# One-core hybrid encoder step: a new order of VectorE, ScalarE and SyncE work in the HGRN2 heads and in the latent attention

## The diff under test

In the first stage the products of gates and queries (`queries_late` and `queries_rest`, with the product by the chunk decay) become one block, `queries`, which DVE runs ahead of `sample_states(0)` in every head that projects. In the last such head the low parts of row 0 and of the first group move to either side of `gated("OT0", 0)`, and the high part of row 1 moves to the end of ACT's body. In the attention DVE takes the transposed weights out (`turned`) ahead of the weight splits, and of the first sample keys' low part in the last pair; the last unit's scaling is divided between POOL and ACT; the first sample keys are loaded one group of values earlier, the first cache later, the queries earlier.

```diff
@@ -772,8 +772,6 @@
                         high_o(0)
                 if gla:
                     copy_o("O1", 1, h)
-                    if isinstance(h, int) and h == AH - 1:
-                        high_row(1)
                     if not proj:
                         high_row(6)
                         high_o(1)
@@ -801,6 +799,8 @@
                             xp, xs = chunks(qex)
                             for at, x, w in ((slice(0, NCH), xp, CH), (slice(NCH, NCH + NSEQ), xs, SLEN)):
                                 nc.scalar.copy(decays[odd][:, at].rearrange("p (c o) -> p c o", o=1), x[:, :, w - 1:w]).then_inc(decay_done, 1)
+                    if isinstance(h, int) and h == AH - 1:
+                        high_row(1)
             heads(act, body)
 
         @block.gpsimd
@@ -971,16 +971,16 @@
                         last = nc.vector.scalar_tensor_tensor(out=sts[:, i], in0=sts[:, i], scalar=decays[1 - odd][:, NCH + i:NCH + i + 1], in1=bank(f"SS{n}")[:, j * P:(j + 1) * P], op0=ALU.mult, op1=ALU.add)
                     last.then_inc(out_of[f"SS{n}"], 1)
 
-                def queries_late():
+                def queries():
+                    (q0, q1), (qq0, qq1) = halves(qex), halves(qq)
                     dve.wait_ge(gates[3], h + 1)
                     dve.wait_ge(q_out, h + 1)
                     dve.wait_ge(decay_done, h * 2 + 2)
-                    nc.vector.tensor_tensor(q_late[:], halves(qex)[1], halves(qq)[1], ALU.mult).then_inc(late_done, 1)
-
-                def queries_rest():
-                    q0, qq0 = halves(qex)[0], halves(qq)[0]
+                    nc.vector.tensor_tensor(q_late[:], q1, qq1, ALU.mult).then_inc(late_done, 1)
                     nc.vector.tensor_tensor(q0, q0, qq0, ALU.mult)
                     nc.vector.tensor_tensor(qex[:, SEQ:T], qex[:, SEQ:T], qq[:, SEQ:T], ALU.mult)
+                    dve.wait_ge(late_done, h + 1)
+                    nc.vector.tensor_tensor(q1, q_late[:], chunk_decay(0, odd), ALU.mult).then_inc(operand[3], 1)
 
                 def gates_out():
                     dve.wait_ge(g_step, h)
@@ -1035,7 +1035,11 @@
                     last.then_inc(b_step, 1)
                     if gla:
                         states(1)
+                        if isinstance(h, int) and h == AH - 1:
+                            low_row(0)
                         gated("OT0", 0)
+                        if isinstance(h, int) and h == AH - 1:
+                            low_o(0)
                 else:
                     keys(1)
                     normed(0)
@@ -1052,30 +1056,20 @@
                         low_o(1)
                 if proj and not (isinstance(h, int) and h == AH - 1):
                     low(h + 1, 1 - odd, 0)
-                elif proj:
-                    low_row(0)
-                    low_o(0)
+                if proj:
+                    queries()
                 if gla:
                     sample_states(0)
                     if isinstance(h, int) and h == AH - 1:
                         low_row(1)
-                    if proj:
-                        queries_late()
                     gated("OT1", 1)
                     square(2)
-                    if proj:
-                        queries_rest()
-                    else:
+                    if not proj:
                         low_o(2)
                     normed(2)
                     sample_states(1)
                     gated("SOT", 2)
-                elif proj:
-                    queries_late()
-                    queries_rest()
                 if proj:
-                    dve.wait_ge(late_done, h + 1)
-                    nc.vector.tensor_tensor(halves(qex)[1], q_late[:], chunk_decay(0, odd), ALU.mult).then_inc(operand[3], 1)
                     dve.wait_ge(gates[2], h + 1)
                     nc.vector.tensor_tensor(qin[:], qin[:], qq[:], ALU.mult).then_inc(operand[2], 1)
                 else:
@@ -1817,7 +1811,7 @@
     rsum = big.take("h_rsum", [PB, 1])
     bank = k.bank
     names = ("uq_loaded ukv_loaded ukt_loaded wh_ready wl_ready table_loaded proj_done proj_high proj_out rope_cos rope_moved rope_sin rope_sum rq_high rq_out s_done masked max_done "
-             "exp_done inv_done scale_go p_ready t_done t_high t_out pv_done o_out ql_stored qr_stored qs_ready").split()
+             "exp_done inv_done scale_go p_ready t_done t_high t_out pv_done o_out ql_stored qr_stored qs_ready p_last").split()
     S = {n: m.sem("h_" + n) for n in names}
     gate_loaded = [m.sem(f"h_gate_loaded{i}") for i in range(2)]
     last_gates_loaded = m.sem("h_last_gates_loaded")
@@ -1926,9 +1920,12 @@
                 sp.dma_start(rows("scratch_og", pr, e)[:, GQ * qg:GQ * qg + GQ], gate_of(g, last)).then_inc(og_stored[g % 2], 16)
                 if g + 2 < (NG - 2 if last else NG):
                     load_gate(pr, g + 2, False)
+                if last and g == 0:
+                    sp.wait_ge(S["proj_out"], pr * NP + STEP["QB2"] + 1)
+                    k.samples.load_first_keys(sp)
+                if last and g == 2:
+                    k.samples.load_first_cache(sp)
                 if g == (1 if last else 2):
-                    if last:
-                        k.samples.load_first_cache(sp)
                     sp.wait_ge(S["proj_out"], pr * NP + NP)
                     if not last:
                         load_ukt(pr + 1)
@@ -1936,12 +1933,10 @@
                     sp.dma_start(d["scratch_qr"][bass.ds(pr, 1)].rearrange("o p t -> p (o t)"), flat(qr[0:RD])).then_inc(S["qr_stored"], 16)
                     if last:
                         load_last_gates()
-                        k.samples.load_first_keys(sp)
+                        sp.wait_ge(S["ql_stored"], 16 * PAIRS)
+                        sp.wait_ge(S["qr_stored"], 16 * PAIRS)
+                        k.samples.load_queries(sp)
                 if last and g == 3:
-
-                    sp.wait_ge(S["ql_stored"], 16 * PAIRS)
-                    sp.wait_ge(S["qr_stored"], 16 * PAIRS)
-                    k.samples.load_queries(sp)
                     k.samples.load_second_keys(sp)
 
         pairs(sp, body)
@@ -1952,7 +1947,8 @@
             for u in range(UNITS):
                 pool.wait_ge(S["inv_done"], pr * UNITS + u + 1)
                 pool.sem_inc(S["scale_go"], 1)
-                nc.gpsimd.tensor_scalar(weights_of(u), weights_of(u), rsum[:, u % PB], None, ALU.mult).then_inc(S["p_ready"], 1)
+                x = p[:, u % PB, 0:BANK] if last and u == UNITS - 1 else weights_of(u)
+                nc.gpsimd.tensor_scalar(x, x, rsum[:, u % PB], None, ALU.mult).then_inc(S["p_ready"], 1)
                 if last and u == 6:
 
                     pool.wait_ge(S["proj_out"], PAIRS * NP - 1)
@@ -2041,12 +2037,16 @@
                 mm = nc.tensor.matmul(out, rq[:, e, q], k.kr_h[:, kc], start=False, stop=True)
             mm.then_inc(S["s_done"], 1)
 
-        def turn(pr, u):
+        def turn(pr, u, last):
             e, qb, g = place_of(u)
-            pe.wait_ge(S["p_ready"], pr * UNITS + u + 1)
+            halved = last and u == UNITS - 1
+            if not halved:
+                pe.wait_ge(S["p_ready"], pr * UNITS + u + 1)
             for i, (uu, place, w) in enumerate(TSTEPS):
                 if uu != u:
                     continue
+                if halved:
+                    pe.wait_ge(*((S["p_ready"], PAIRS * UNITS) if place else (S["p_last"], 1)))
                 if i >= TB:
                     pe.wait_ge(S["t_out"], pr * len(TSTEPS) + i - TB + 1)
                 else:
@@ -2099,7 +2099,7 @@
                     scores(pr, u + 3)
                 if u >= 4 and u % 4 < 2 and u not in VALUES_FIRST:
                     values(pr, u // 4 * 2 - 2 + u % 2, first)
-                turn(pr, u)
+                turn(pr, u, last)
             values(pr, NG - 2, first)
             if not last:
                 proj(pr + 1, "R2", False)
@@ -2215,6 +2215,10 @@
                         split_high(act, pr + 1, i)
                 if u % 2 and u + 3 < UNITS:
                     exp(pr, u + 3)
+                if last and u == UNITS - 2:
+                    x = p[:, (UNITS - 1) % PB, BANK:SEQ]
+                    act.wait_ge(S["inv_done"], PAIRS * UNITS)
+                    nc.scalar.activation(x, x, ACT.Identity, scale=rsum[:, (UNITS - 1) % PB]).then_inc(S["p_last"], 1)
                 turned(pr, u)
                 if u % 2 == 0:
                     beside(u + 1)
@@ -2364,15 +2368,15 @@
                     largest(pr, u + 3)
                 if u >= 4 and u % 4 < 2 and u not in VALUES_FIRST:
                     gated(pr, u // 4 * 2 - 2 + u % 2, last)
+                if u == UNITS - 1 and not last:
+                    sines(pr + 1, 0)
+                    gated(pr, NG - 2, last)
+                turned(pr, u)
                 if u in SPLITS and not last:
                     for i in SPLITS[u]:
                         split_low(dve, pr + 1, i)
```

(8 more changed lines are left out.)

## The program it belongs to

```python
def gla_chunked(q, k, v, log_f, s0, chunk):            # per head, layer A
    b = jnp.cumsum(log_f, axis=2)                      # within a chunk
    q_in = q * jnp.exp(b - b_mid)
    k_in = k * jnp.exp(b_mid - b)
    scores = jnp.where(causal, jnp.einsum('bnlhk,bnshk->bnhls', q_in, k_in), 0.0)
    o_intra = jnp.einsum('bnhls,bnshv->bnlhv', scores, v)
    chunk_state = jnp.einsum('bnshk,bnshv->bnhkv', k * jnp.exp(b_last[:, :, None] - b), v)
    # scan over chunks: s = exp(b_last) * s + chunk_state
    o_inter = jnp.einsum('bnlhk,bnhkv->bnlhv', q * jnp.exp(b), s_prev)
    return o_intra + o_inter, s_final
...
def latent_attend(q_lat, q_rope, c, kr, w_uv, mask):   # layer B
    s = (jnp.einsum('bqhk,bsk->bhqs', q_lat, c)
         + jnp.einsum('bqhr,bsr->bhqs', q_rope, kr)) * ATTN_SCALE
    p = jax.nn.softmax(jnp.where(mask, s, NEG_INF), axis=-1)
    return jnp.einsum('bqhk,khv->bqhv', jnp.einsum('bhqs,bsk->bqhk', p, c), w_uv)
...
x = layer_norm(ALPHA * x + out, ln_g, ln_b)            # after each layer
```

## Baseline

| quantity | value |
|---|---|
| median of 3 runs | 1891.45 us (1890.91 to 1892.0) |
| the profiled execution: own time, span | 1891.19 us, 1889.4 us |
| PE busy | 1864.4 us (99%) |
| DVE busy | 1057.6 us (56%) |
| ACT busy | 738.3 us (39%) |
| POOL busy | 439.0 us (23%) |
| chain that ended last | PE 58%, DVE 5%, issue 3%, ACT 2%, DMA 1% |
| granted TensorE clock, mean | 0.998 |

### Its profile

How to read it: one execution, slowest core, us unless ns; L and a number is a source line. 1 busy time by engine, 2 the same in 40 slices (tenths; PEclk the granted TensorE clock), 3 DMA queues, 4 the chain that set the end, 5 groups by cost and what they waited for, 6 DMA issues and landing times.

```text
span 1889.4 us, 30276 instructions
## 1 busy us (share of the span) xinstructions
PE 1864.4 (99%) x11256; PEld 1745.7 (92%) x11256; DVE 1057.6 (56%) x1867; ACT 738.3 (39%) x1291; POOL 439.0 (23%) x342
## 2 busy tenths in 40 slices
PE   9999999999999999999999999999999999999998
PEld 7899999999988999999999999999999989998886
DVE  3126665566768512332366676666766669953642
ACT  3233233323422221221355555555555567751100
POOL 0002233223321010000032432434324344400000
PEclk9999999999999999999999999999999999999999
DMA  7120222222154412223302111211121075563521
GB/s 260 55 86 24 83 82 82 71 82 72 62 194 165 131 45 71 82 88 116 111 26 67 42 53 49 62 50 46 53 71 37 26 235 179 177 224 130 162 90 45
DMA packets 162059, 178.91 MB, mean 95 GB/s; under 512 B 23376, under 2 KB 137424, under 8 KB 161712
## 3 DMA queue, kind: packets, MB, share of 16 engines
q1 hardware_dynamic: 155632, 158.08, 26.3%
q10 hardware_dynamic: 6160, 19.14, 2.9%
q0 software_dynamic: 176, 0.43, 0.1%
HBM read 130.86 MB, written 46.76 MB: 94 GB/s over the span
## 4 chain that ended last, share of the span: by engine, by line
PE 58%; DVE 5%; issue 3%; ACT 2%; DMA 1%; SPq 1%; DVEq 0%; ACTq 0%
PE ps L114 17%; PE ps L116 17%; PE ps L115 17%; PE ps L2058 2%; ACT h_p L2171 1%; DVE h_mx L2296 1%; PE ps L2040 1%; PE ps L2041 1%; DVE h_pt_l L108 1%; DVE h_w_l L108 1%; DMA s_own_raw<-scratch_own 1%; PE ps L2607 1%; DMA scratch_og<-h_gate 1%; ACT h_pt_h L103 0%; PE ps L1356 0%
## 5 line engine op out<-in xcount | busy, mean ns | idle before, releaser
L1955 POOL TENSOR_SCALAR h_p<-h_p,h_rsum 128x128 f32<-128x128 f32 (+7 forms) x128 | 220.9, 1726 | 432.1 <-DVE h_rsum L2300 431.7
L114 PE MATMUL ps<-act_h,a_w_l 128*128 128x384 f32 x576 | 204.3, 355 | 0.0
L116 PE MATMUL ps<-act_h,a_w_h 128*128 128x384 f32 x576 | 195.0, 339 | 0.0
L115 PE MATMUL ps<-act_l,a_w_h 128*128 128x384 f32 x576 | 194.9, 338 | 0.0
L114 PE MATMUL ps<-act_h,m_c_l 128*128 128x384 f32 x480 | 163.0, 340 | 0.0
L116 PE MATMUL ps<-act_h,m_c_h 128*128 128x384 f32 x480 | 162.6, 339 | 0.0
L115 PE MATMUL ps<-act_l,m_c_h 128*128 128x384 f32 x480 | 162.5, 339 | 0.0
L108 DVE TENSOR_TENSOR h_pt_l<-ps,h_pt_h 128x128 fp32r<-128x128 f32 (+2 forms) x192 | 100.3, 550 | 50.5 <-ACT h_pt_h L103 50.4
L103 ACT ACTIVATE h_pt_h<-ps 128x128 fp32r<-128x128 f32 (+2 forms) x192 | 86.9, 489 | 104.4 <-PE ps L2058 104.1
L2171 ACT ACTIVATE h_p<-ps,h_mx 128x128 f32<-128x128 f32 (+7 forms) x128 | 94.7, 740 | 60.7 <-DVE h_mx L2296 60.1
L114 PE MATMUL ps<-o_w,o_g 128*128 128x512 f32 x288 | 112.3, 390 | 0.0
(11 more groups left out here) (317 smaller groups left out, 4977.2 us busy)
## 6 DMA issues: line engine op xcount, KB each, us to landing
a_w_raw<-in_w_in_a SPq DMA_DIRECT2D x24, 512.0 KB, 5.0
m_c_raw<-in_w_in_b SPq DMA_DIRECT2D x20, 512.0 KB, 4.1
scratch_gate<-m_sg SPq DMA_DIRECT2D x16, 576.0 KB, 5.2
o_w_raw<-in_w_out_b SPq DMA_DIRECT2D x16, 512.0 KB, 5.8
h_gate<-scratch_gate SPq DMA_DIRECT2D x62, 128.0 KB, 2.0
scratch_og<-h_gate SPq DMA_DIRECT2D x62, 128.0 KB, 1.7
s_ct_raw<-in_cache_ckv_turned SPq DMA_DIRECT2D x7, 1024.0 KB, 5.3
o_g_raw<-scratch_og SPq DMA_DIRECT2D x24, 256.0 KB, 4.3
```

The costliest lines, as they stand in the source:

```text
L114: nc.tensor.matmul(out, ll, rh, start=first, stop=False)
L115: nc.tensor.matmul(out, lh, rl, start=False, stop=False)
L116: return nc.tensor.matmul(out, lh, rh, start=False, stop=last)
L1955: nc.gpsimd.tensor_scalar(weights_of(u), weights_of(u), rsum[:, u % PB], None, ALU.mult).then_inc(S["p_ready"], 1)
```

## A guess before measuring

PE, busy for 99% of the span, was taken to bound the kernel, so every new wait is paid in full. Terms: -11.5 + 18 + 8 + 1 = +15.5 us, so 1907 us, range 1879 to 1912.

## On the chip

The kernel now needs 1.1% more time.

The changed kernel takes 1911.95 us (median of 4 runs, 1909.37 to 1912.43) against 1891.72 us before in the same comparison: the ratio is 1.0106, with a 95% interval of 1.0093 to 1.0119. It is slower by some 20 us. The profiled execution has a span of 1910.5 us; PE is busy for 1872.9 us, 8.5 us more than before with the same 11256 matmuls, and idle for 37.6 us instead of 25.0.

The account below looks back on a forecast made before the run.

Parts of the forecast that it names:

- The main cause: Recurrence heads: query products ahead of the first sample states make SS1 start near 460.7, 3 us late.
- The order of turns: First stage, DVE and POOL: three products end about 456.4, `kin` runs until about 459.0, then the fourth takes 0.6 us.
- The outcome on the other side: First stage: fourth product ahead of `kin`, SS1 waits 0.3 us at most, 1880 us; faster was given 0.32.
- the prediction's collision: First stage: a DVE product that starts during POOL's `kin` lasts until after its end, 3.00 us.
- Size of the waits: SS1 of the recurrence heads: 3 us late each, 18 us over heads 1 to 6; about 2 us in the last.
- The clock: Behind each 3 us gap at SS1 the clock probably falls: up to 1.7 us a head, about 8 us in all.
- The end of the last head: Last recurrence head: two short PE waits at its end give back 1 us.
- The attention: Attention: shorter waits, divided scaling, no clock fall and earlier loads together give about -11.5 us.
- the waits on `h_pt_l`: Attention: eight PE waits, 6.8 us, nearly all of it goes with `turned` in front of the low parts.
- Dividing the last unit's scaling: Attention: the 2.2 us behind POOL's last scaling go, since ACT takes half of it.
- the earlier loads: Attention: earlier sample loads may give 1 us.
- a clock that no longer falls: Attention, after the gap at the last scaling: about 3.4 us at clock 0.50, which cost some 1.7 us.

## Looking back

### Why the prediction was right, and where its terms were off

**The main cause.** The kernel became slower because VectorE runs the four products of gates and queries ahead of the first sample states, which TensorE needs for its step SS1. The prediction said that this would make TensorE wait in every recurrence head, since a VectorE product that meets GpSimd's `kin` product (the gates into the keys) lasts until after its end. That is what happened in six of the seven heads. TensorE waits 15.6 us at SS1 over the seven. With the query products alone put back the kernel took 1889.47 us instead of 1911.95, and the kernel before with nothing but these products moved took 1914.64 us against 1892.24.

**The mechanism, told apart from a long queue.** In heads 1 to 6 the products' own work would have fitted. In the changed kernel the fourth product stands on the timeline for 3.13 us, of which 2.6 lie beside the 2.69 us of `kin`. When GpSimd was made to wait until that product was done, with VectorE's order untouched, it took 0.68 us, six of the seven waits vanished (0.2 us a head is left of them), and the kernel took 1891.70 us: one wait added to GpSimd won 20 us. The Trainium skill, page "SBUF — State Buffer", section "Who interferes with whom", says that a VectorE instruction with two SBUF inputs contends with a GpSimd instruction that reads SBUF, and that one with at most one SBUF input, outside the 2-port modes, does not. The traces agree on both: 3.13 against 0.68 us for the product, and 1.11 us for the sample states, which read PSUM, beside `kin` and without it.

**The order of turns.** The prediction let the two engines take turns and had `kin` slip in between the third product and the fourth. The changed trace shows just that in heads 1 to 6: `kin` starts at 472.53 and the fourth product at 472.64. The outcome on the other side, in which the fourth product goes first and the wait nearly vanishes, was the right alternative: it is what the wait added on GpSimd brought about. The time was then 1891.70 us and not the 1880 that was worked out for it, since the attention gave little back. In the last head the prediction's collision did not take place: the fourth product went first, in 0.68 us, and TensorE's wait of 1.4 us was there with the wait on GpSimd added too. What the rows show instead is that the three products ahead of it stand for 1.78, 0.95 and 1.13 us beside GpSimd's products ahead of `kin`; no run varied that alone.

**Size of the waits: 20 us forecast, 15.6 measured.** 18 us were forecast for heads 1 to 6 (3 us each) and 2 for the last. Each of the six waits was 2.4 us, because `kin` started some 0.5 us earlier than worked out; the last head's was 1.4 us.

**The clock: 8 us forecast, about 4.6 measured.** The prediction took a stretch at a granted clock of 0.50 (the level of 1.2 GHz) as probable behind each of the waits. The clock fell behind three of the seven. SS1 starts at 197.36, 254.19 and 309.48 in the first three heads: 56.83 us apart where the clock fell in between, 55.29 where it did not, and 52.64 before the change. So a fall costs 1.54 us, and a wait of 2.37 us costs 2.65 with the restart. Six times 2.65, three times 1.54 and some 1.7 for the last head make 22.2 us, against the 22.4 us by which the last SS1 starts later.

**The end of the last head.** The two short waits of TensorE there were to give back 1 us; 0.6 came. One of them (0.78 us) went, the other shrank by 0.1, from 0.9 to 0.8 us.

**The attention: -11.5 us forecast, about -0.6 measured.** This is the step that was wrong. The weights' low parts moved behind the transposed weights did what was forecast in kind: the waits on `h_pt_l`, the low part of the transposed attention weights, fell from 6.8 to 1.8 us, and the first seven pairs won 4.1 us. Dividing the last unit's scaling between GpSimd and ScalarE removed TensorE's wait of 2.2 us for it, but TensorE still waits 0.8 us at these transposes in the changed kernel, and 2.0 us with the query products put back. And the prediction counted 1 us of gain for the earlier loads and 1.7 for a clock that no longer falls. Instead a new wait and a new stretch at 0.50 came with the loads, and the last pair lost 3.5 us. SyncE's rows in the changed kernel show why:

```profile
1538.04 0.38 SPq L2515 DMA_DIRECT2D s_ql_raw<-scratch_ql  x1
1538.47 0.65 SPq L2516 DMA_DIRECT2D s_qr_raw<-scratch_qr  x1
1539.16 1.01 SPq L1920 DMA_DIRECT2D scratch_og<-h_gate  x1
1551.60 0.33 SPq L1899 DMA_DIRECT2D h_gate<-scratch_gate  x1
```

The queries (2048 and 512 KB) are issued just ahead of a 128 KB store, which took 12.4 us to land instead of the usual 1.7. The next gate is loaded into the room that this store frees, so its load is issued only at 1551.60, and VectorE gates at 1553.87:

```profile
1553.87 0.42 DVE L2322 TENSOR_TENSOR h_gate<-ps,h_gate 128x256 f32<-128x256 f32 x1 [4.39 <-DMA h_gate<-scratch_gate]
```

TensorE waits 5.6 us for it and then works at 0.50 for about 5 us. With the old order of loads alone put back that wait was 1.1 us, the last pair took 40.9 us instead of 44.1 (40.6 before the change), and the kernel took 1907.90 us, 4 us less.

**How near the number came.** The forecast was 1907 us, with a range of 1879 to 1912. A loss that was put 5 us too high in the heads (27 with the gain at their end, against 21.8) and a gain that was put 11 us too high in the attention partly cancelled. That the sum came within 5 us is luck of this kind, and the measured 1911.95 us lies at the very top of the range, nearer to its end than the changed kernel's own runs lie to one another (1909.37 to 1912.43). What was right is the direction and the mechanism of the loss in heads 1 to 6.

**What stays open.** A wait of about 0.25 us per pair is left on `h_pt_l`, whose cause was not followed up, what decides behind which gap of 2.4 us the clock falls was not found, and why the wait for the gate is 5.6 us in the changed kernel but 4.3 with the query products put back was not looked into.

### What to carry to other kernels

When VectorE and GpSimd both work on SBUF, the time of a VectorE product of two SBUF operands can be set by what GpSimd starts just before it (3.13 us instead of 0.68 here): lay their queues side by side in turns before moving work ahead of something that TensorE waits for. A short wait on the engine that is not in a hurry can be worth more than a new order on the one that is. And a large load put ahead of a small store delayed here what that store frees (12.4 us to landing instead of 1.7), so count the small transfers that queue behind it before calling an earlier load free.

### What the runs showed of the hardware that was not expected

The granted clock fell to 0.50 behind three of the changed kernel's seven waits at SS1, all three of 2.4 us, and not behind three others of the same length. With the old order of loads put back, which changes nothing in these heads, it fell behind two of them. In the kernel before with the query products alone moved the stretches of 10 to 13 us around its seven waits show it at 0.83 to 0.86 four times and at 1.00 three times. A gap of this length was in this kernel a risk of some 1.5 us more, not a certain cost.

In the last head, where the low part of the next weights (2.28 us in the other heads) does not stand in VectorE's row, the turns fell the other way and the fourth product (L983) went first, in 0.68 us, while `kin` shows 3.06:

```profile
527.32 1.78 DVE L979 TENSOR_TENSOR a_q_late<-a_qex,a_qq 128x512 f32<-128x512 f32 x1
529.02 0.95 DVE L980 TENSOR_TENSOR a_qex<-a_qex,a_qq 128x512 f32<-128x512 f32 x1
529.89 1.13 DVE L981 TENSOR_TENSOR a_qex<-a_qex,a_qq 128x128 f32<-128x128 f32 x1
530.95 0.68 DVE L983 TENSOR_TENSOR a_qex<-a_q_late,a_decay 128x512 f32<-128x512 f32 x1
...
531.05 3.06 POOL L849 TENSOR_TENSOR a_kin<-a_kin,a_kk 128x1152 f32<-128x1152 f32 x1
```
